# Halo rows of the gated pieces transposed without padding, one halo gate moved ahead, one norm's first half cut in two

## The edit

It does three things. The halo buffer has 64 rows, and its transposes read 64 rows and write 64 columns; a group transposes its own pieces first and its halo pieces after them, where they took turns before. The zeroing of the pad rows goes. In the first SwiGLU's second slab (c = 1), ScalarE's activation of the halo rows stands before its copy of the first piece's transposes (`hidden_hi`) and before the next rounding, and VectorE's halo gate before `hidden_lo` and the next split. In norm 3, VectorE writes the first half of the new rows in two quarters, and TensorE and ScalarE take the first two of its four transposes after the first quarter; those transposes go to other PSUM banks.

```diff
-    u_pad = [sb(f"u_halo{r}", [P, BANK]) for r in range(2)]
-    u_halo = [u_pad[r][0:HALO, :] for r in range(2)]
+    u_halo = [sb(f"u_halo{r}", [HALO, BANK]) for r in range(2)]
...
+        if n == 3:
+
+            banks[0] = (ps[:, 2:4, :].rearrange("p b (k t) -> p (b k) t", t=2 * P)[:, :, 0:P], banks[0][1])
...
-            for r in range(2):
-                pool.wait_ge(ws_zero, 1 + r)
-                nc.gpsimd.memset(u_pad[r][HALO:P, :], 0.0).then_inc(ws_zero, 1)
...
+                    elif n == 3 and q == 0:
+                        pe.wait_ge(quarter_new, 1)
...
+                        if n == 3 and q == 0 and i == 2:
+                            mm.then_inc(quarter_tr, 1)
+                            pe.wait_ge(h_new, Y_BEFORE[n, t] + 1)
...
+                dst = [view[:, i // 2, i % 2, :] if e < N_U else view[:, i, :] for i in range(n)]
                 for i in range(n):
-                    dst = view[:, i // 2, i % 2, :] if e < N_U else view[:, i, :]
-                    mm = nc.tensor.transpose(dst[:, 0:P], u_own[r][:, i * P:(i + 1) * P], ident[:, :])
-                    if tok > P:
-                        mm = nc.tensor.transpose(dst[:, P:2 * P], u_pad[r][:, i * P:(i + 1) * P], ident[:, :])
+                    mm = nc.tensor.transpose(dst[i][:, 0:P], u_own[r][:, i * P:(i + 1) * P], ident[:, :])
+                for i in range(n if tok > P else 0):
+                    mm = nc.tensor.transpose(dst[i][:, P:TOK], u_halo[r][:, i * P:(i + 1) * P], ident[0:HALO, 0:HALO])
...
+                elif n == 3 and q == 0:
+                    act.wait_ge(quarter_tr, 1)
...
+                    if n == 3 and q == 0 and i == 2:
+                        act.wait_ge(x_tr, XT_BEFORE[n, t] + 1)
...
                     silu(layer, c)
+                    if layer == 0 and c == 1:
+                        halo_silu(c)
                     if c >= 1:
                         hidden_hi(H_F[layer] + c - 1)
                     hi(base + 2 * c + 1 + NW)
-                    if layer == 0:
+                    if layer == 0 and c != 1:
                         halo_silu(c)
...
+                if n == 3:
+
+                    columns = [slice(0, BANK // 2), slice(BANK // 2, BANK), columns[1]]
...
+                    if layer == 0 and c == 1:
+                        halo_gate(c)
                     if c >= 1:
                         hidden_lo(e - 1)
                     lo(base + 2 * c + 1 + NW)
```

More of the change, by code:

```diff
@@ L339, in build_trunk @@
     h_sq, h_mean, h_root = sem("h_sq"), sem("h_mean"), sem("h_root")
+    quarter_new, quarter_tr = sem("quarter_new"), sem("quarter_tr")
     x_tr, x_hi, x_lo, x_scaled = sem("x_tr"), sem("x_hi"), sem("x_lo"), sem("x_scaled")
@@ L371, in xt_banks @@
             return [(ps[:, XT_HALO_BANK[n], :].rearrange("p (k t) -> p k t", k=KT), slice(0, KT))]
-        return [(ps[:, TR + q, :].rearrange("p (k t) -> p k t", k=KT // 2), slice(q * KT // 2, (q + 1) * KT // 2))
-                for q in (own_halves(n) if n else range(2))]
+        banks = [(ps[:, TR + q, :].rearrange("p (k t) -> p k t", k=KT // 2), slice(q * KT // 2, (q + 1) * KT // 2))
+                 for q in (own_halves(n) if n else range(2))]
+        if n == 3:
+            banks[0] = (ps[:, 2:4, :].rearrange("p b (k t) -> p (b k) t", t=2 * P)[:, :, 0:P], banks[0][1])
+        return banks
     def piece_of_x(n, t, e):
@@ L508, in _ @@
             nc.gpsimd.memset(ws[CHUNK:P, :, 0:CHUNK], 0.0).then_inc(ws_zero, 1)
-            for r in range(2):
-                pool.wait_ge(ws_zero, 1 + r)
-                nc.gpsimd.memset(u_pad[r][HALO:P, :], 0.0).then_inc(ws_zero, 1)
-            pool.wait_ge(ws_zero, 3)
+            pool.wait_ge(ws_zero, 1)
             def root(value, ms, rstd, mean_done, root_done, count, scale):
@@ L799, in _ @@
                     pe.wait_ge(ws_placed, 1)
-                    pe.wait_ge(ws_zero, 3)
+                    pe.wait_ge(ws_zero, 1)
                 if s >= 2:
@@ L1397, in residual @@
                 dve.wait_ge(y_gain, Y_BEFORE[n, t] + (1 if t == "h" else 2))
-                for c in ([slice(0, D)] if t == "h" else [half_of(o) for o in own_halves(n)]):
+                columns = [slice(0, D)] if t == "h" else [half_of(o) for o in own_halves(n)]
+                if n == 3:
+                    columns = [slice(0, BANK // 2), slice(BANK // 2, BANK), columns[1]]
+                for i, c in enumerate(columns):
                     dst = xn_own if n == 4 else h_tile[t]
                     nc.vector.scalar_tensor_tensor(out=dst[:, c], in0=tmp[t][:, c], scalar=y_rstd[t][:, 0:1], in1=h_tile[t][:, c],
-                                                   op0=ALU.mult, op1=ALU.add).then_inc(h_new, 1)
+                                                   op0=ALU.mult, op1=ALU.add).then_inc(quarter_new if n == 3 and i == 0 else h_new, 1)
             def hidden_lo(e):
@@ L1542, in _, with halo_gate @@
                 lo(U_G0 + i)
+            def halo_gate(c):
+                r = c % 2
+                dve.wait_ge(act_halo, N_V + N_U + c + 1)
+                nc.vector.scalar_tensor_tensor(out=u_halo[r][:, 0:256], in0=u_halo[r][:, 256:BANK], scalar=h_rstd["h"][:, 0:1],
+                                               in1=u_halo[r][:, 0:256], op0=ALU.mult, op1=ALU.mult).then_inc(hidden, 1)
             def ffn(layer):
```

## What the kernel has to compute

```
# gmlp: u, v halves of gelu(hn @ w_in + b_in); v normed, mixed over 128 tokens
gated = u * mixed.reshape(bsz, seq, GMLP_HALF)
return gated @ w_out
...
def swiglu(hn, w_gate_up, w_down):
    gate, up = jnp.split(hn @ w_gate_up, 2, axis=-1)
    return (jax.nn.silu(gate) * up) @ w_down
...
    h = h + rms_norm(mix, norm_mix_post[layer])
    ff = swiglu(rms_norm(h, norm_ffn_pre[layer]), f_w_gate_up[layer], f_w_down[layer])
    h = h + rms_norm(ff, norm_ffn_post[layer])
```

## Baseline

| what | before |
|---|---|
| device time, median of 3 | 448.82 us |
| the profiled execution | 448.77 us; span of its slowest core 447.0 us |
| TensorE matmul busy | 436.5 us, 98% |
| VectorE, ScalarE busy | 339.7 us, 281.2 us |
| granted TensorE clock, mean of the core | 0.996 |
| TensorE busy from 172 to 246 us | 74.00 of 74.00 us |
| 32 matmuls 128x512 in a row, in the chain of waits | 7.25 us |
| transposes of `u_own` (L740) | 60, 0.27 us each from start to end |
| padded transposes of `u_halo` (L742) | 38, 0.27 us each from start to end |
| half splits (L1338) inside norm 3 | 2, 1.22 us each |

### Its profile

One profiled execution on the slowest core, in us unless ns is written; L12 is line 12 of the kernel. 1 busy time (PEld: TensorE's weight loads), 2 busy tenths in 40 slices (PEclk: granted clock), 3 DMA queues, 4 the chain that ended last, 5 costly groups with the idle time before them and its releaser, 6 DMA issues.

```text
span 447.0 us, 5380 instructions; the slowest of 8 cores (445.3 to 447.0 us)
## 1 busy us (share of the span) xinstructions
PE 436.5 (98%) x2054; PEld 350.6 (78%) x2054; DVE 339.7 (76%) x368; ACT 281.2 (63%) x339; POOL 31.2 (7%) x53
## 2 busy tenths in 40 slices
PE   8899999999999999999999999999999999999994
PEld 7688887777887787888888888877767788888883
DVE  2859689998646969666767645379887999999882
ACT  3788655554346787566565553385866987778751
POOL 3202020000010600000000000040000100000000
PEclk9999999999999999999999999999999999999998
DMA  8999979865642499866655656620899899999941
GB/s 198 340 345 335 327 267 266 298 224 191 207 180 94 158 290 301 287 235 229 241 188 196 239 226 244 225 95 0 248 309 350 308 309 329 348 338 345 345 160 47
DMA packets 16957, 110.19 MB, mean 247 GB/s; under 512 B 2506, under 2 KB 2506, under 8 KB 4388
## 3 DMA queue, kind: packets, MB, share of 16 engines
q1 hardware_dynamic: 16740, 109.78, 72.2%
q10 hardware_dynamic: 192, 0.07, 0.1%
HBM read 109.32 MB, written 0.52 MB: 246 GB/s over the span
## 4 chain that ended last, share of the span: by engine, by line
PE 85%; DVE 6%; DMA 4%; ACT 3%; issue 1%; POOL 0%; SPq 0%; DVEq 0%; POOLq 0%; ACTq 0%
PE ps L586 55%; PE ps L593 22%; DMA raw<-weights 4%; DVE WL L1333 2%; PE ps L740 2%; DVE XS L1350 1%; PE ps L742 1%; PE ps L718 1%; PE ps L755 1%; ACT WH L1035 1%; PE ps L887 1%; PE ps L752 1%; ACT prob L1287 1%; ACT XS L1087 1%; PE ps L955 0%
## 5 line engine op out<-in xcount | busy, mean ns | idle before, releaser
L1333 DVE TENSOR_TENSOR WL<-raw,WH 128x2048 fp32r<-128x2048 f32 x94 | 214.1, 2288 | 50.5 <-ACT WH L1035 49.7
L1035 ACT ACTIVATE WH<-raw 128x2048 fp32r<-128x2048 f32 x96 | 183.4, 1915 | 58.9 <-PE ps L586 53.0
L586 PE MATMUL ps<-WH,XS 128*128 128x512 f32 x480 | 121.1, 393 | 0.6 <-ACT WH L1128 0.5
L586 PEld LDWEIGHTS ps<-WH,XS 128*128 128x128 f32 x480 | 89.1, 188 | 19.9 <-ACT WH L1128 0.7
L586 PE MATMUL ps<-WL,XS 128*128 128x512 f32 x240 | 65.3, 391 | 1.1 <-DVE WL L1414 1.1
L586 PE MATMUL ps<-WH,HS 128*128 128x512 f32 x240 | 59.5, 390 | 0.0
L586 PEld LDWEIGHTS ps<-WL,XS 128*128 128x128 f32 x240 | 45.0, 188 | 11.6 <-DVE WL L1414 2.2
L586 PEld LDWEIGHTS ps<-WH,HS 128*128 128x128 f32 x240 | 44.9, 188 | 9.3
L593 PE MATMUL ps<-WH,XS 128*128 128x512 f32 x152 | 42.7, 400 | 0.1
L593 PE MATMUL ps<-WL,XS 128*128 128x512 f32 x152 | 41.4, 392 | 0.1
L593 PEld LDWEIGHTS ps<-WL,XS 128*128 128x128 f32 x152 | 28.3, 188 | 7.1 <-DVE WL L1333 1.4
(11 more groups left out here) (173 smaller groups left out, 423.3 us busy)
## 6 DMA issues: line engine op xcount, KB each, us to landing
raw<-weights SPq DMA_DIRECT2D x98, 1024.0 KB, 10.0
ln<-ln_gb SPq DMA_DIRECT2D x4, 512.0 KB, 15.6
g_post<-gains SPq DMA_DIRECT2D x4, 512.0 KB, 8.6
raw<-weights SPq DMA_DIRECT2D x2, 512.0 KB, 9.4
h_own<-x_own SPq DMA_DIRECT2D x1, 512.0 KB, 5.1
y<-xn_own SPq DMA_DIRECT2D x2, 256.0 KB, 2.1
h_halo<-x_halo SPq DMA_DIRECT2D x1, 256.0 KB, 6.9
ws<-ws_first SPq DMA_DIRECT2D x1, 256.0 KB, 20.8
```

Of the source, the lines that this page charges most:

```text
L586: mm = nc.tensor.matmul(dst, own_part(x, k, part), w[split(u) % NW][:, slot * width:(slot + 1) * width], start=k == first, stop=k == last)
L1035: nc.scalar.activation(WH[split(i) % NW][:, :], raw[r][:, :], ACT.Copy).then_inc(w_hi, 1)
L1333: nc.vector.tensor_tensor(WL[split(i) % NW][:, :], raw[RAW[i][0]][:, :], f(WH[split(i) % NW][:, :]), ALU.subtract).then_inc(w_lo, 1)
```

## A guess before measuring

The prediction took TensorE to bound the kernel where the change acts: 448.8 + 2.6 (feed-forward groups) + 0.6 (gating groups) - 0.7 (earlier halo gate) + 0 (quarters) = 451.3 us, range 450.0 to 452.5.

## Timing with the edit

Run time stayed within half a per cent, up by 0.48%.

The changed kernel takes 451.44 us against 448.82 us (medians of 5 runs each). The ratio is 1.0048, with a 95% interval of 1.0034 to 1.0061: slower by 2.2 us (1.5 to 2.7). The two plain medians are 2.6 us apart, inside that interval.

What follows compares the result with a forecast made beforehand.

Steps and rivals of the forecast that it cites:

- an excursion: TensorE changing from 128-row to 64-row operands and back, once in each of 15 groups: about 0.32 us each.
- a block of eight 64-row transposes: Already in the kernel: transposes 0.07 us apart, 0.88 us together with extra time on 16 matmuls, 0.56 being the work itself.
- +0.24 us to each of 11 feed-forward groups: Two own and two halo transposes on TensorE go from 0.44 to 0.68 us; +2.6 us in all.
- +0.16 us to each of 4 gating groups: Four own and four halo transposes on TensorE go from 0.88 to 1.04 us; +0.6 us in all.
- idle time of 0.33 and 0.39 us ahead of weight loads: TensorE idle where a 64-row load follows 128-row ones, and on the way back; said to show the same cost.
- TensorE bounds, so the costs add up: From 172 to 246 us TensorE has no idle time, so each group's time adds to the end almost one for one.
- The earlier halo gate: TensorE's single 0.64 us wait goes; gate done some 3 us sooner, the delayed copy not needed for several us: -0.7 us.
- The new rows of norm 3 in three pieces: ScalarE starts earlier, but the second half's low part ends the wait; 0.1 us extra instruction, 0.1 us gap closes: 0.
- The forecast's strongest rival: Idle time at row changes belongs to its surroundings; 38 transposes save 1.5 us, gate 0.7: 446.6 us; chance of faster 0.07.

## Afterwards

### Why the prediction held in direction and size, and where its terms were off

The prediction was 451.3 us, slower; measured were 451.44 us against 448.82. By the ratio of the times the change costs 2.2 us (1.5 to 2.7), by the distances inside the traces 2.6; the forecast had +2.5.

**The main cause.** The halo transposes lost their padding, and with it TensorE has to go from 128-row operands to 64-row ones and back once in each of 15 groups. That costs about 0.3 us each time, more than the smaller transposes save: a group of two own and two halo transposes with the four matmuls behind it takes 1.63 us in place of 1.38. Shown by three kernels: with the unpadded transposes alone the kernel took 452.27 us, already more than with the whole change; with the same transposes mixed one by one with 128-row ones, 38 excursions in place of 15, it took 459.16 us against 448.90; with the order changed and the padding kept it took 448.81 us against 449.11, no difference.

**The size of the term.** The forecast took 0.32 us for an excursion from a block of eight 64-row transposes that the kernel before already had, and 0.07 us for each unpadded transpose in place of 0.11. It gave +0.24 us to each of 11 feed-forward groups; measured was +0.25 (1.63 against 1.38 us) at one group and +0.26 over eight. It gave +0.16 us to each of 4 gating groups (4 own and 4 halo transposes); measured was +0.15 (1.89 against 1.74), and the stage with those four grew by 0.58 us. The split was a little off: that block gives 0.08 us on the way in and 0.24 on the way out, and the groups showed about 0.13 and 0.2. Two readings were weaker than they looked. The unpadded transposes stand 0.06 us apart rather than 0.07 (four take 0.39 us, two take 0.27). And the forecast called idle time of 0.33 and 0.39 us ahead of weight loads the same cost, where the 64-row mixing matmuls lose 0.13 us on the way in and the matmuls behind them 0.2: the idle time is a sign of the change and not its price. Reasoning from a place where the same shapes already stood side by side was what made this forecast possible.

**TensorE bounds, so the costs add up.** It held but for one group, and for that only while the halo gate stood late. With the unpadded transposes alone, the first feed-forward group's cost vanished in the wait for the second slab's halo gate (5.67 us from its transposes to the second group's, before 5.63), and the stage grew by 2.62 us, which is about ten groups at 0.26 and not eleven. With the gate moved ahead all eleven count: the unpadded transposes then add 2.93 us to the stage (152.00 to 154.93 us).

**The earlier halo gate, forecast at -0.7 us.** The mechanism was right: the wait of 0.64 us is gone, the gate starts 1.7 us after the first group's transposes in place of 5.2, and neither the copy nor the split that now come later made a new wait. TensorE is busy for all of the 86.00 us from 160 to 246, before for 85.36. The size was off, in a way that the forecast did not see. Without the unpadded transposes the gate is worth 0.85 us (the stage went from 152.85 to 152.00 us); together with them it is worth 0.54 us (155.47 to 154.93 us), since the first group's cost had already taken a part of the wait. The forecast added the two terms as if each were independent of the other.

**The new rows of norm 3 in three pieces, forecast at 0.** Nearly so: TensorE went on 5.95 us after the new rows began, where it had been 6.02. ScalarE began half a microsecond sooner, but the second half's low part stands on VectorE behind two splits of 1.22 us. VectorE had a gap of 0.22 us to give back, where the forecast had read 0.1, and the extra instruction took 0.14 of it.

**The forecast's strongest rival** was that the idle time around 64-row operands belonged to what surrounded them and not to the rows, which would have given 446.6 us. The mixed order rules it out: a 64-row transpose took 0.20 us and the 128-row one behind it 0.26, in the gating groups as in the feed-forward ones, where a padded pair took 0.11 each.

The stages and the norm sum to 0.58 + 2.08 - 0.07 = 2.6 us, which is the difference of the medians. What isn't settled: why the change of rows costs this. That the narrow operand's 64 columns are innocent was shown with ordinary matmuls only (with 128 rows and 64 columns the transpose behind them takes 0.12 us and not 0.26), not with transposes; and 32-row operands weren't tried.

### What to carry to other kernels

Zero padding that keeps all of TensorE's operands at 128 rows can be cheaper than the smaller shape: here a 64-row transpose saves 0.04 us and an excursion costs about 0.3, so by estimate some 8 of them in a row only break even. The block of eight that the kernel already had fits this: 0.64 us and 0.24 more on the 16 matmuls behind it make 0.88, which is 8 x 0.11; it was not run with padding. Where both shapes are needed, put those with fewer rows in one block; mixed one by one, with 38 changes there and back in place of 15, the same instructions cost 6.9 us more. Before an "unneeded" pad is removed, look in the profile for a place where the kernel already makes that change of shape, and count the distances up to the end of the matmuls behind it, since part of the cost is booked there.

### What the runs showed of the hardware that had not been expected

The cost of an excursion is split, and the profile labels only a part of it. On the way in, the two halo transposes took 0.27 us where two at 0.07 make 0.14; on the way out the next four 128x512 matmuls took 1.14 us in place of 0.94. Over the 15 groups the profile reports only 2.5 us of weight-load idle ahead of the halo transposes, where 15 excursions at 0.3 make 4.5, and 4.0 us over 38 excursions in the mixed order, where only 14 of the 38 loads are counted as having been late.

A transpose isn't needed for it, nor a narrow moving operand. The spatial mixing of the gMLP has four ordinary matmuls of 64 rows in each gating group, with a moving operand of 256 columns; they take 1.00 us where four of 128 rows and 256 columns take 0.87, and the four 128x512 matmuls behind them 1.13 us in place of 0.91 to 0.94. So both kernels pay a like excursion there, four times. Their stationary operand is 64 columns wide, so these rows alone don't tell its rows from its width.

A float32 matmul of 128 rows by 64 columns took 0.17 us for its two instructions, about 0.09 each, between the 0.07 of a 64-row and the 0.11 of a 128-row transpose.
